# Hybrid attention, pooling and mixture-of-experts layer: merge's first gate column moved into the front stage, head 0 staged there, packed expert rows

## What was changed

Five things. (1) The gate products of merge's column 0 and their sigmoids move to the end of front, between the last mixing products, with their weights loaded behind the last row tile; the order of the last tiles' work on TensorE, ScalarE and VectorE is rearranged, and VectorE's first row scaling goes before its angle arithmetic. (2) Queries, keys and values of head 0 are copied in front by VectorE, ScalarE and GpSimd instead of at the beginning of attend. (3) The `w_attn_out` and `w_pool_out` weights of column 0 are loaded during attend; merge begins with their products alone, and loads columns 1 and 2 as it begins. (4) The 32 rest rows of an expert item are gathered as 128 quarter rows of 256 channels, so that 2 transposes bring them in, and their results are kept for all 8 tiles in `yR` and transposed 4 tiles at a time. VectorE evicts each result tile with two instructions (rest and main part) instead of one; the store of the rest goes out in pieces of 128 channels. (5) The first two down tiles of an item are interleaved on TensorE, the transposed rows of the next item go to other PSUM banks, and the filling of PSUM with zeros ahead of the first item is gone.

```diff
+                GATES = ((TP0, Q0), (BL, Q1))
...
+                        sp.wait_ge(sem("xT_psum"), T)
+                        for j, at in enumerate((GATE_A, GATE_P)):
+                            sp.dma_start(wg_first[j], w_in[:, at:at + P].rearrange("(k p) n -> p k n", p=P)).then_inc(sem("w_gates"), 16)
...
+                        pool.wait_ge(sem("v_kept"), T)
+                        pool.tensor_copy(vst[0], v_full[:, :, 0, :])
...
                         turn(T - 1)
-                        pool_channels(T - 2, (0, 1))
+                        pool_channels(T - 2, (0,))
                         latents(T - 1)
                         turn_latents(T - 2)
-                        mix(T - 3)
+                        pool_channels(T - 2, (1,))
                         heads(T - 2)
-                        pool_channels(T - 2, (2, 3))
                         turn_latents(T - 1)
-
                         pe.wait_ge(sem("biases"), 32)
-                        pe.wait_ge(sem("mixed"), T - 2)
+                        pe.wait_ge(sem("mixed"), T - 3)
                         for j in range(n_bias):
                             t = pe.transpose((BL, MIX)[j // 4][:, (j % 4) * P:(j % 4 + 1) * P], b_rows[:, j, :], ident[:, :])
                         t.then_inc(sem("bias_psum"), 1)
                         heads(T - 1)
+                        pool_channels(T - 2, (2, 3))
+                        pe.wait_ge(sem("bias_dn"), 1)
+                        mix(T - 3)
                         pool_channels(T - 1, (0, 1, 2, 3))
-                        pe.wait_ge(sem("bias_dn"), 1)
+
+                        def gates(n, j):
+                            if n == 0 and j == 0:
+                                pe.wait_ge(sem("w_gates"), 32)
+                            if j == 1:
+                                pe.wait_ge(sem("q_tmp"), T)
+                            elif n == 1:
+                                pe.wait_ge(sem("bias_gu"), 1)
+                            for k in range(K):
+                                m = pe.matmul(GATES[n][j][:, :], wg_first[j][:, k, :], hT[:, k, n * BANK:(n + 1) * BANK],
+                                              start=(k == 0), stop=(k == K - 1))
+                            m.then_inc(sem("gates_psum"), 1)
+                        gates(0, 0)
                         mix(T - 2)
+                        gates(1, 0)
+                        gates(0, 1)
                         mix(T - 1)
+                        gates(1, 1)
...
                         keep_v(T - 2)
-                        keep_u(T - 2)
                         head_norms(T - 2)
                         act.wait_ge(sem("bias_psum"), 1)
-                        act.activation(bias_gu[:, :], BL[:, :], ACT.Copy)
+                        act.activation(bias_gu[:, :], BL[:, :], ACT.Copy).then_inc(sem("bias_gu"), 1)
                         squares(T - 1)
                         keep_v(T - 1)
                         head_norms(T - 1)
+                        keep_u(T - 2)
+                        keep_mix(T - 3)
                         keep_u(T - 1)
+                        act.wait_ge(sem("rotated"), T + 2)
+                        act.activation(kst[0], k_full[:, :, 0, :], ACT.Copy)
+
+                        def gate(n, j, order):
+                            act.wait_ge(sem("gates_psum"), order)
+                            act.activation(gate_first[n][j], GATES[n][j][:, :], ACT.Sigmoid)
+                        gate(0, 0, 1)
                         keep_mix(T - 2)
+                        gate(1, 0, 2)
+                        gate(0, 1, 3)
                         keep_mix(T - 1)
+                        gate(1, 1, 4)
...
+                        scale(0)
                         angles()
-                        scale(0)
...
+                        heads(T - 1)
                         windows(T - 2)
-                        heads(T - 1)
                         windows(T - 1)
+                        dve.wait_ge(sem("rotated"), T + 2)
+                        dve.tensor_copy(qst[0], q_full[:, :, 0, :])
...
+                    @block.sync
+                    def _(sp):
+                        for w, source in zip(wy_first, (w_attn_out, w_pool_out)):
+                            sp.dma_start(w, source[:, 0:P].rearrange("(k p) n -> p k n", p=P)).then_inc(wy_here, 16)
...
-                        pool.tensor_copy(vst[0], v_full[:, :, 0, :]).then_inc(sem("fetched"), 1)
+                        pool.sem_inc(sem("fetched"), 1)
                         fetch(1, 1)
...
                         def turn_head(h, b):
-                            if is_first(h):
-                                pe.wait_ge(sem("fetched_0"), 2)
...
                         def start():
-                            act.activation(kst[0], k_full[:, :, 0, :], ACT.Copy).then_inc(sem("fetched_0"), 1)
                             keep_q(0, 0)
...
                         def start():
-                            dve.tensor_copy(qst[0], q_full[:, :, 0, :]).then_inc(sem("fetched_0"), 1)
                             maxes(0, 0)
...
-                        load(0, 0)
                         load(1, 1)
+                        load(2, 0)
...
                         sp.dma_start(view(arena_w, 0, K, D), w_o.rearrange("(k p) n -> p k n", p=P)).then_inc(sem("w_o"), 16)
-                        with sp.Fori(1, K // 2) as i:
-                            for b in (0, 1):
-                                wait_value(sp, sem("psum_full"), 4 * i + (2 * b - 2))
-                                load(2 * i + b, b)
+                        for c in range(3, K):
+                            sp.wait_ge(sem("psum_full"), 2 * c - 2)
+                            load(c, c % 2)
...
-                        column(0, 0)
+                        pe.wait_ge(wy_here, 32)
+                        for n in (0, 1):
+                            for j, (src, kk) in enumerate(((attnT, KA), (mixedT, KO))):
+                                for k in range(kk):
+                                    m = pe.matmul(banks[4 * n + 2 + j][:, :], wy_first[j][:, k, :], src[:, k, n * BANK:(n + 1) * BANK],
+                                                  start=(k == 0), stop=(k == kk - 1))
+                            m.then_inc(sem("psum_full"), 1)
...
+        QUARTERS = P // REST
+        QW = D // QUARTERS
+        xq = view(arena_a, D, QW)
...
+        idx_b = view(arena_m, 11 * WIDTH + 33, 1).bitcast(I32)
+        idx_q = view(arena_m, 11 * WIDTH + 34, 1).bitcast(I32)
+        rows_listed, rows_here, rows_split = (top.enter_context(nc.semaphore(n)) for n in ("rows_listed", "rows_here", "rows_split"))
+        h2_quarters = h2_dram.rearrange("s (q w) -> (s q) w", w=QW)
...
             pool.dma_start(idx_a, list_dram[bass.ds(slot, P), :]).then_inc(rows_listed, 16)
-            pool.dma_start(idx_b, list_dram[bass.ds(slot + P, REST), :]).then_inc(rows_listed, 16)
-            wait_value(pool, rows_listed, 32 * i + 32)
+            for q in range(QUARTERS):
+                pool.dma_start(idx_b[q * REST:(q + 1) * REST, :], list_dram[bass.ds(slot + P, REST), :]).then_inc(rows_listed, 16)
+            wait_value(pool, rows_listed, 80 * i + 80)
+            pool.tensor_scalar(idx_q, idx_b, float(QUARTERS), quarter[:, :], ALU.mult, ALU.add).then_inc(rows_split, 1)
             pool.indirect_dma_start(xg, None, h2_dram, bass.IndirectOffsetOnAxis(idx_a, 0)).then_inc(rows_here, 16)
-            pool.indirect_dma_start(xg2, None, h2_dram, bass.IndirectOffsetOnAxis(idx_b, 0)).then_inc(rows_here, 16)
+            wait_value(pool, rows_split, i + 1)
+            pool.indirect_dma_start(xq, None, h2_quarters, bass.IndirectOffsetOnAxis(idx_q, 0)).then_inc(rows_here, 16)
             wait_value(pool, rows_here, 32 * i + 32)
...
+                y_b = view(arena_a, 3 * D, 2, P)
...
+                yT = view(arena_m, 12 * WIDTH, K, P)
+                yR = view(arena_m, 12 * WIDTH + K * P, K, REST)
                 GU, TX, DN, YA, YB = banks[0:3], banks[3], banks[4:6], banks[6], banks[7]
-                fill_bank = (DN[0], TX, DN[1], GU[2])
+                x_rest, x_bank = YB, (TX, YA)
...
+                            if not isinstance(i, int):
+                                wait_value(pe, sem("y_kept"), 3 * i)
                             if rest:
-                                for j, bank in enumerate(fill_bank):
-                                    if j == 3 and not isinstance(i, int):
-                                        wait_value(pe, sem("gu_read"), KF * i - 2)
-                                    for h in (0, 1):
-                                        d = 2 * j + h
-                                        pe.transpose(bank[:, h * WIDTH + P:(h + 1) * WIDTH], xg2[:, d * P:(d + 1) * P], ident[0:REST, 0:REST])
-                            for j, bank in enumerate(fill_bank):
-                                if j == 3 and not rest:
```

(138 more changed lines are left out.)

22 lines of the change are left out of this document (8 added, 14 removed).

## What the kernel has to compute

```python
h = rmsnorm(x, g_mix)
q_lat, kv_lat, k_rope_in, pool_in, gate_logits = split(h @ w_in)
y_attn = mla_branch(q_lat, kv_lat, k_rope_in, ...) @ w_attn_out   # 8 heads, causal
y_pool = pool_branch(pool_in, w_pool, pool_scale) @ w_pool_out    # trailing windows 2/4/8/16
gate_a, gate_p = split(sigmoid(gate_logits))
x = x + (gate_a * y_attn + gate_p * y_pool) @ w_o
x = x + moe(rmsnorm(x, g_ffn), ...)      # top 4 of 32 experts
# in one expert, for its rows xb:
gu = xb @ w_gate_up[e] + b_gate_up[e]
act = (clip(up, -7, 7) + 1) * min(gate, 7) * sigmoid(1.702 * gate)
y = act @ w_down[e] + b_down[e]
x = x + sigmoid(rmsnorm(x, g_ple) @ w_ple_gate) * (p @ w_ple)
```

## The kernel as it stood

| what | value |
|---|---|
| median of 3 runs | 2701.09 us (2699.08 to 2701.32) |
| profiled execution, own time | 2699.28 us |
| span of its records | 2697.7 us |
| granted TensorE clock, mean | 0.975 of full speed |
| TensorE busy (PE) | 2545.2 us, 94% of the span |
| L1469, gate and up products of the experts | 976.7 us in 8192 instructions |
| L1487, down products of the experts | 517.0 us in 4096 instructions |
| L1591, VectorE's eviction of a result tile, 160 columns | 256 of 384 ns |
| L978, products of merge | 225.2 + 112.5 us |

### Profiler output for the unedited kernel

The page is one execution under the profiler, slowest core; times in us unless marked ns, Lnnn a source line. Parts: engine busy times, 40 slices in busy tenths (PEclk is TensorE's granted clock), DMA queues, the critical chain, the costliest instruction groups (busy, mean ns, idle before and its releaser), DMA issues. The chain is left out here.

```text
span 2697.7 us, 46868 instructions
## 1 busy us (share of the span) xinstructions
PE 2545.2 (94%) x16926; PEld 2092.8 (78%) x16926; DVE 875.2 (32%) x2370; ACT 466.6 (17%) x1095; POOL 290.4 (11%) x421
## 2 busy tenths in 40 slices
PE   8978888999989679999999999999999999999599
PEld 6756664444445379999999999999999999999444
DVE  4756652000013532222222222232323232323253
ACT  3334441000001101111111111111111111111132
POOL 2440000000002310000000000000000000000220
PEclk9989999999999889999999999999999999999799
DMA  4000003111036467678777778788897979786441
GB/s 135 24 1 1 0 0 109 47 37 33 23 136 131 119 226 274 231 262 290 266 268 287 269 269 307 276 292 299 288 329 279 326 284 327 288 322 234 164 164 72
DMA packets 263816, 518.81 MB, mean 192 GB/s; under 512 B 11937, under 2 KB 43313, under 8 KB 263762
## 3 DMA queue, kind: packets, MB, share of 16 engines
q1 hardware_dynamic: 236946, 445.55, 47.6%
q0 software_dynamic: 14432, 38.95, 4.3%
q10 hardware_dynamic: 12384, 33.56, 3.3%
HBM read 484.33 MB, written 33.70 MB: 192 GB/s over the span
## 5 line engine op out<-in xcount | busy, mean ns | idle before, releaser
L1469 PE MATMUL bank<-arena_a,arena_w 128*128 128x128 f32 (+4 forms) x8192 | 976.7, 281 | 2.9 <-DVE bank L1561 2.9
L1469 PEld LDWEIGHTS bank<-arena_a,arena_w 128*128 128x128 f32 x8192 | 970.4, 191 | 3.2 <-issue 3.2
L1487 PE MATMUL bank<-arena_a,arena_w 128*128 128x128 f32 (+4 forms) x4096 | 517.0, 282 | 6.7 <-issue 6.7
L1487 PEld LDWEIGHTS bank<-arena_a,arena_w 128*128 128x128 f32 x4096 | 497.1, 191 | 12.9 <-issue 12.9
L1580 DVE TENSOR_SCALAR arena_m<-bank,arena_m 128x160 f32<-128x160 f32 x256 | 98.3, 384 | 635.0 <-PE bank L1469 635.0
L978 PE MATMUL bank<-arena_h,arena_w 128*128 128x512 f32 x512 | 225.2, 598 | 8.7 <-DMA arena_w<-in_w_pool_out_dram 8.7
L1591 DVE TENSOR_SCALAR arena_m<-bank,arena_m 128x160 f32<-128x160 f32 x256 | 98.3, 384 | 394.7 <-PE bank L1487 391.4
L978 PEld LDWEIGHTS bank<-arena_h,arena_w 128*128 128x128 f32 x512 | 98.3, 192 | 132.5 <-issue 123.6
L1532 ACT ACTIVATE arena_m<-arena_m 128x160 f32<-128x160 f32 x256 | 84.4, 336 | 663.0 <-DVE arena_m L1580 662.6
L1383 POOL DMA_DIRECT2D arena_m<-slot_tokens x33 | 19.3, 585 | 1206.6 <-issue 1201.8
L1538 ACT ACTIVATE arena_a<-bank 128x512 f32<-128x512 f32 x64 | 38.2, 597 | 612.1 <-PE bank L1501 612.1
(11 more groups left out here) (280 smaller groups left out, 2133.3 us busy)
## 6 DMA issues: line engine op xcount, KB each, us to landing
arena_w<-in_w_gate_up_dram SPq DMA_DIRECT2D x124, 2048.0 KB
arena_w<-in_w_down_dram SPq DMA_DIRECT2D x62, 2048.0 KB, 12.3
expert_rows<-arena_a ACTq DMA_DIRECT2D x32, 512.0 KB, 4.5
arena_w<-in_w_in_dram SPq DMA_DIRECT2D x18, 512.0 KB, 5.2
arena_a<-in_x_dram SPq DMA_DIRECT2D x16, 512.0 KB, 3.3
arena_w<-in_w_gate_up_dram ACTq DMA_DIRECT2D x4, 2048.0 KB
arena_w<-in_w_o_dram SPq DMA_DIRECT2D x1, 4096.0 KB, 14.7
arena_w<-in_w_down_dram ACTq DMA_DIRECT2D x2, 2048.0 KB, 20.9
```

What stands on the lines that cost most here:

```text
L1469: m = pe.matmul(GU[f % 3][:, to:to + width], w[c][:, k, at:at + P], xT[:, k, 0:width], start=(k == 0), stop=(k == K - 1), skip_group_check ...
L1487: m = pe.matmul(DN[d % 2][:, 0:width], wd[c][:, k, at:at + P], actT[:, k, 0:width], start=(k == 0), stop=(k == KF - 1))
```

## A guess before measuring

The prediction took TensorE, busy for 94% of the span, to bound the kernel wherever the change acts. From 2701 us it took 29 (experts), 7 (merge) and 3 (front), giving 2662 us, range 2645 to 2680.

## On the chip

Faster: a run takes 1.7% less time than it did.

The changed kernel takes 2655.28 us in the median (2653.82 to 2656.76), against 2701.2 us: a ratio of 0.9831 with a 95% interval of 0.9814 to 0.9848, or 46 us less (41 to 50). The two profiled executions took 2699.28 and 2656.76 us, with spans of 2697.7 and 2655.1 us.

What follows compares the result with a forecast made beforehand.

Steps and rivals of the forecast that it cites:

- The forecast had 29 us: Experts stage: transposes removed on the way out and in, waits ahead of down products and zero filling together save 29 us.
- Fewer transposes on the way out: Experts, result side: 108 of 159 rest transposes go, each taking 0.11 us of TensorE, saving 12 us.
- Fewer and larger transposes on the way in: Experts, row side: eight rest transposes at 0.7 us become two at about 0.2 us in 18 items, saving 9 us.
- Interleaving the first two down tiles: Experts: interleaving closes most of the 14 waits ahead of the first two down tiles, 6 us of 6.7.
- Zero filling gone: Experts: without the zero filling, about 2 of 2.9 us of waiting close.
- Merge, forecast 7 us: Merge: the 8.7 us wait for column 0's weights closes but for about 2 us between blocks, saving 7 us.
- Front, forecast 3 us: Front: the 6.6 us ahead of attention mostly stay; rearranged tiles may close one wait and open another, counted as 3 us.
- The gate products that "only change place": Column 0's gate products, moved from merge to front: they only change place, with no saving counted for them.
- The rival, 98 us for two evictions of a result tile: Experts: 256 tiles each wait up to 384 ns for a second eviction, about 2760 us; given little, slower overall 0.05.

## Looking back

### Why the prediction was right, and where its steps were not

The forecast was 2662 us, 2645 to 2680, and the kernel took 2655.28 us: the direction and the sum held, but two of the reasons did not, and one cost was left out.

- **The main cause of the measured 46 us is fewer and better placed row transposes in the experts stage.** With the experts stage of before behind the new first stages the kernel took 2685.86 us, where the full change on the same chip would be at 2653 (0.9831 of the 2698.81 us that the kernel before took there): 33 of the 46 us are this stage (27 us by the spans of the traced executions). The forecast had 29 us.
- **Fewer transposes on the way out, forecast 12 us: right.** Eighteen wide items lost 6 transposes each at 0.109 us from start to start. Putting 108 idle ones back ahead of the result transposes cost 10.8 us.
- **Fewer and larger transposes on the way in, forecast 9 us: right in kind, a little high.** In a wide item two transposes take 0.22 us together where eight took 0.60 us; this is 7 us over 18 items. The forecast took 0.7 us for the eight, from their busy time. Another 0.20 us went between these transposes and the down products, 3.6 us in all; 0.14 us of it was a late start of the down products that the list of waits did not show. With the transposes on the way out these terms make 1.23 of the 1.32 to 1.42 us by which a wide item became shorter; the rest, some 2.5 us in all, is not assigned.
- **Interleaving the first two down tiles, forecast 6 us: the gain was there, the reason was wrong.** With the two tiles in sequence again the kernel took 2652.02 us, no different, and no wait came back. What had made TensorE wait was that two of the four PSUM banks for the next item's rows were the banks of the down tiles: the products had to stay behind ScalarE's copy of those rows, which stood behind a sigmoid. With the rows put back into these two banks, and the tiles in sequence, a wait came back in each of the 32 items, and the kernel took 2678.64 us, 25 us more. The Trainium skill, "PSUM — Partial Sum Buffer", section "PSUM bank collisions raise a hardware error", says that the hardware does not arbitrate two engines in one bank at the same time and asks for a semaphore by bank, not by address. No run here has such a collision in it, and here the data asked for the wait too, since the products go to columns in which the rows lay.
- **The size of that wait, 6.7 us listed.** Narrow items became 0.55 to 0.61 us shorter where 0.47 us was listed for each, because a gap is counted from the modelled end of a pipelined transpose. From start to start the down products came 1.51 us behind the row transposes before and come 0.87 us behind them now.
- **Zero filling gone, forecast 2 us: closed, and paid back.** The wait ahead of the first products fell from 2.9 to 1.1 us, but gathering the rest as quarter rows made the wait for the first rows longer, 31.3 instead of 28.6 us, which the forecast left out; with the experts stage of before it was 28.6 us again. The first 32 products took 7.59 instead of 6.01 us: the granted clock was 0.50 for their first 6 us, where it had been 0.55 for 3.3 us.
- **Merge, forecast 7 us: right, a little low.** The wait for the weights of column 0 fell from 8.7 to 0.9 us. Behind the old wait the granted clock was 0.50 for 5 us (the lower of the two levels, 1.2 GHz); behind the new one it is 1.00 from the start, some 2 to 3 us more. The page "TensorE: Matmul & The Clock Gate" of the Trainium skill, Part 1, says that the throttled state is the default and activity releases it; the two clocks behind a wait of 8.7 and one of 0.9 us agree with it.
- **Front, forecast 3 us from the rearranged tiles: the wrong term.** The forecast did not price the exchange of VectorE's first row scaling and its angle arithmetic. It is worth 4.3 us in the trace: with the old order the stage behind merge begins at 760.25 instead of 755.94 us. That this is near the 3 us is luck. The stages up to merge won 14.3 us: 10.0 us are merge's, 7.8 us of wait and the clock, and 4.3 us are net of an attention that begins 7.1 us earlier, with the 28.0 us of moved products taken off, and takes 2.8 us longer.
- **The gate products that "only change place": not settled.** With them back in merge and the weights loaded early all the same, merge's wait is 0.9 us too: the early weights closed it, not the move. The kernel then took 2657.15 us, where the full change would be at 2653 on the same chip, with overlapping intervals. In front the move filled 4.6 us of waiting: the stretch from the last pooling products to attention is 35.4 us with the 28.0 us of moved products in it, against 12.0 us without. In the traced executions attention took 234.2 us with the move and 230.0 without, with its first 15 us at a granted clock of 0.50 and 0.87, which takes that gain back. But the traced execution without the move was 5 to 7 us faster than the other three of that kernel, so whether the loss goes with the move stays open.
- **The rival, 98 us for two evictions of a result tile, did not come.** The forecast's path to slower was that they would not fit behind the next tile's products. They take 250 and 342 ns instead of one of 384 ns, and the list of waits has TensorE behind one of them once, for 0.7 us behind the last item.

### What to carry to other kernels

When one engine is never idle inside a stage, price a removed instruction by the distance from start to start and look for late starts in the same way, since a late start shorter than the pipeline's tail leaves no gap in a list of waits. A PSUM bank that takes the next item's operand and then a product of this item ties the product to another engine's copy; giving the two separate banks closed 14 listed waits and 18 hidden ones here. Loading a stage's first weights during the stage before closed merge's wait by itself; whether moving the products too gained anything is open.

### What was not expected of the hardware

With the gate products at the end of front, TensorE's wait ahead of attention was about as long as without them (5.96 us against 6.38 us, and 6.59 us before the change), and yet the granted clock stayed at 0.50 for the first 15 us of attention, where it came to 0.87 without them and 0.78 before. TensorE was busy for 14.32 of these 15 us, and the clock did not rise. It was 0.50 in the traces of the five other runs with these products in front, too. Without them there is one trace of each kernel, and the 0.87 comes from the fastest of four executions, 2651.26 us against 2656.31 to 2658.30 us. So whether the products or the single execution set this apart stays open.
